# Last down projection, norm and first products of the next stage by halves of 320 tokens, in a two-layer diffusion trunk

### What does this kernel compute?

```python
def swiglu(h, w1, w3, w2):
    return (jax.nn.silu(h @ w1) * (h @ w3)) @ w2          # D_FF = 2816

def trunk_layer(x, cond, lp, ctx):
    mod = (jax.nn.silu(cond) @ lp['mod_w'] + lp['mod_b'])[:, None, :]
    sh1, sc1, g1, shm, scm, gm, sh2, sc2, g2 = jnp.split(mod, N_MOD, axis=-1)
    h = rms_norm(x, lp['norm_ffn1']) * (1.0 + sc1) + sh1
    x = x + 0.5 * g1 * swiglu(h, lp['ffn1_w1'], lp['ffn1_w3'], lp['ffn1_w2'])
    h = rms_norm(x, lp['norm_mix']) * (1.0 + scm) + shm
    out, k_new, v_new, s_new = token_mix(h, lp, ctx)      # h @ w_in ... @ w_out
    x = x + gm * out
    h = rms_norm(x, lp['norm_ffn2']) * (1.0 + sc2) + sh2
    x = x + 0.5 * g2 * swiglu(h, lp['ffn2_w1'], lp['ffn2_w3'], lp['ffn2_w2'])
    return x, k_new, v_new, s_new
# DEPTH = 2 layers for both streams, then one final rms_norm
```

### What was edited?

The last down projection of each feed-forward goes through its 8 outputs twice, first for tokens 0 to 319 and then for tokens 320 to 639, and its accumulators are three pairs of banks instead of two. Squares, sums, ones products, root, reciprocal and norm are made for each half of 320 tokens on its own. The ones products of the first half stand behind the second output of the second half; root, reciprocal and the first two norm chunks of the first half stand among the later additions. The first products of the next stage do the first half of the tokens for all 8 chunks, with the ones products of the second half behind chunk 1, and then the second half. The input projection takes four units as its first products, no longer two. The last block of the output projection is done by halves in the same way. For four first blocks to be split ahead, they lie in buffers 4, 1, 5 and 3, and the last down block in 0 and 2 (it was 2 and 3). The initial norm, and the last squares, are made by halves too.

```diff
--- before.py
+++ after.py
@@ -93,7 +92,7 @@
 
 def down_unit(i, g):
 
-    return (LAST_DOWN if last_down(i) else 4) + g
+    return 2 * g if last_down(i) else 4 + g
 
...
@@ -102,7 +101,50 @@
 
 def down_use(i):
 
-    return NB_FF if last_down(i) else i
+    return NB_FF - 1 if last_down(i) else i + 1
...
+def first_unit(w, c):
+    return 1 + 2 * w if c else 4 + w
+def up_unit(i, w, c):
+    return first_unit(w, c) if isinstance(i, int) and i == 0 else 2 * w + c
+def up_use(i, c):
+    return i if c or isinstance(i, int) and i == 0 else i - 1
+def mix_unit(s, c, use):
+    return (4 + c, 1 + 2 * c, 2 * c)[s] if isinstance(use, int) and use == 0 else 2 * s + c
+OUT_UNITS = ((4, 5), (1, 3), (4, 5), (0, 2))
+OUT_USES = ((3, 3), (4, 3), (4, 4), (4, 4))
+def half_parts(h):
+    return ((0, 0, CTX), (1, CTX, 320)) if h == 0 else ((1, 320, T),)
+def sq_count(st, h, c):
+    if st == 2:
+        return 2 * c + h + 1 if c < 6 else 12 + 2 * h + c - 5
+    return 8 * h + c + 1
+def sum_count(st, h, c):
+    if st == 2:
+        return 2 * (c - 1) + h + 1 if c < 6 else 11 + h
+    return 6 * h + c
 
 
 OUT_BLOCKS = (1, 1, 2)
...
@@ -505,10 +549,22 @@
 
             def sums(l, st):
 
-                for c in range(1, KC - 1):
-                    pool.wait_ge(sq_ready.sem, sq_ready.at(l, 8 * st + c + 1))
-                    pool.tensor_tensor(ssum, sqr[:, 0, :] if c == 1 else ssum, sqr[:, c % 2, :], ALU.add).then_inc(sum_ready.sem, 1)
+                def add(h, c):
+                    lo, hi = HALVES[h]
+                    pool.wait_ge(sq_ready.sem, sq_ready.at(l, 16 * st + sq_count(st, h, c)))
+                    pool.tensor_tensor(ssum[:, lo:hi], sqr[:, 0, lo:hi] if c == 1 else ssum[:, lo:hi], sqr[:, c % 2, lo:hi],
+                                       ALU.add).then_inc(sum_ready.sem, 1)
                     pool.drain()
+                if st == 2:
+                    for c in range(1, 6):
+                        for h in range(2):
+                            add(h, c)
+                    for h in range(2):
+                        add(h, 6)
+                else:
+                    for h in range(2):
+                        for c in range(1, KC - 1):
+                            add(h, c)
 
 
             def load_mod(l, n):
...
@@ -614,7 +670,7 @@
                         wait_k(mk)
                     mh, ml = rhs
                     for p_, (wt, mv) in enumerate(((wh, mh), (wh, ml), (wl, mh))):
-                        for lo, hi in HALVES:
+                        for lo, hi in halves:
                             last = pe.matmul(pair(q)[:, lo:hi], wt[:, wk * P:(wk + 1) * P], mv(mk, lo, hi),
                                              start=start and i == 0 and p_ == 0, stop=stop and i == n - 1 and p_ == 2)
                 return last
@@ -622,15 +678,27 @@
             h_rhs = (lambda k, lo, hi: hh[:, k, lo:hi], lambda k, lo, hi: hl[:, k, lo:hi])
             k8 = [(k, k) for k in range(KC)]
 
-            def square_sums(l, st):
-                pe.wait_ge(sum_ready.sem, sum_ready.at(l, 6 * st + 6))
-                for lo, hi in HALVES:
-                    fp32(pair(0)[:, lo:hi], ones, ssum[:, lo:hi], True, False)
-                pe.wait_ge(sq_ready.sem, sq_ready.at(l, 8 * st + 8))
-                for lo, hi in HALVES:
-                    mm = fp32(pair(0)[:, lo:hi], ones, sqr[:, 1, lo:hi], False, True)
-                mm.then_inc(ss_done.sem, 1)
+            def square_sums(l, st, h):
+                lo, hi = HALVES[h]
+                pe.wait_ge(sum_ready.sem, sum_ready.at(l, 12 * st + sum_count(st, h, 6)))
+                fp32(pair(0)[:, lo:hi], ones, ssum[:, lo:hi], True, False)
+                pe.wait_ge(sq_ready.sem, sq_ready.at(l, 16 * st + sq_count(st, h, 7)))
+                fp32(pair(0)[:, lo:hi], ones, sqr[:, 1, lo:hi], False, True).then_inc(ss_done.sem, 1)
+            def first_products(l, st, units, base):
+                for u in units:
+                    pe.wait_ge(split_full[u].sem, split_full[u].at(l, base(u) + 1))
+                for h in range(2):
+                    for k in range(KC):
+                        pe.wait_ge(h_ready.sem, h_ready.at(l, 16 * st + 8 * h + k + 1))
+                        for q, u in enumerate(units):
+                            mm = chunk_product(q, u, [(k, k)], rhs=h_rhs, start=k == 0, stop=k == KC - 1, halves=HALVES[h:h + 1])
+                            if h and k == KC - 1:
+                                mm.then_inc(unit_done[u].sem, 1)
+                        if l + st and h == 0 and k == 1:
+                            square_sums(l, st, 1)
 
             def modulation_rows(l, n, half):
 
...
@@ -668,24 +736,12 @@
                     for w in range(2):
                         if w and between:
                             between()
-                        u = 2 * w + c
-                        pe.wait_ge(split_full[u].sem, split_full[u].at(l, ubase[u] + i + 1))
+                        u = up_unit(i, w, c)
+                        pe.wait_ge(split_full[u].sem, split_full[u].at(l, ubase[u] + up_use(i, c) + 1))
                         n = 2 * NB_FF * f + 2 * i + c
                         ev_ = sil_ready if w == 0 else gf_ready
                         pe.wait_ge(ev_.sem, ev_.at(l, n))
                         chunk_product(w, u, k8, rhs=h_rhs).then_inc(unit_done[u].sem, 1)
-                def up_first():
...
@@ -706,7 +762,28 @@
                                 mm.then_inc(unit_done[down_unit(i, g)].sem, 1)
                         if o < KC - 1:
                             mm.then_inc(y_done.sem, 1)
-                up_first()
+                def last_down_halves(i):
+                    par = 2 * (i % 2)
+                    for g in range(2):
+                        u = down_unit(i, g)
+                        pe.wait_ge(g_ready.sem, g_ready.at(l, 2 * NB_FF * f + 2 * i + g + 1))
+                        pe.wait_ge(split_full[u].sem, split_full[u].at(l, ubase[u] + down_use(i) + 1))
+                    rhs = (lambda k, lo, hi: gh[:, par + k, lo:hi], lambda k, lo, hi: gl[:, par + k, lo:hi])
+                    for h in range(2):
+                        for o in range(KC):
+                            n = 8 * h + o
+                            pe.wait_ge(acc_used.sem, acc_used.at(l, abase + 8 * i + n - 2))
+                            for g in range(2):
+                                mm = chunk_product(1 + n % 3, down_unit(i, g), [(o, g)], start=g == 0, stop=g == 1, rhs=rhs, halves=HALVES[h:h + 1])
+                                if n == 15:
+                                    mm.then_inc(unit_done[down_unit(i, g)].sem, 1)
+                            if n < 15:
+                                mm.then_inc(y_done.sem, 1)
+                            if h and o == 1 and not (f == 1 and l + 1 == DEPTH):
+                                square_sums(l, 1 if f == 0 else 3, 0)
+                first_products(l, st, [first_unit(w, c) for c in range(2) for w in range(2)], lambda u: ubase[u])
                 if pairs:
                     with pe.Fori(1, 1 + pairs) as i:
                         n = i + (first - 1)
@@ -724,9 +801,7 @@
                         up(i, 0)
                         up(i, 1)
                         down(i - 1)
-                down(NB_FF - 1)
-                if f == 0 or l + 1 < DEPTH:
-                    square_sums(l, 1 if f == 0 else 3)
+                last_down_halves(NB_FF - 1)
 
 
             pe.wait_ge(tables_in, 16)
...
@@ -762,22 +838,14 @@
 
 
                 def project(q, s, c, use):
-                    u = 2 * s + c
+                    u = mix_unit(s, c, use)
                     pe.wait_ge(split_full[u].sem, split_full[u].at(l, un_mix(u) + use + 1))
                     pe.wait_ge(acc_used.sem, acc_used.at(l, ACC_PROJ + q - 1))
                     chunk_product(2 + c, u, k8, rhs=h_rhs).then_inc(unit_done[u].sem, 1)
 
+                first_products(l, 1, [mix_unit(s, c, 0) for s in range(2) for c in range(2)], un_mix)
                 for c in range(2):
-                    pe.wait_ge(split_full[c].sem, split_full[c].at(l, un_mix(c) + 1))
-                for k in range(KC):
-                    pe.wait_ge(h_ready.sem, h_ready.at(l, 8 + k + 1))
-                    for c in range(2):
-                        mm = chunk_product(2 + c, c, [(k, k)], rhs=h_rhs, start=k == 0, stop=k == KC - 1)
-                        if k == KC - 1:
-                            mm.then_inc(unit_done[c].sem, 1)
-                for s in range(1, 3):
-                    for c in range(2):
-                        project(2 * s + c, s, c, 0)
+                    project(4 + c, 2, c, 0)
                 with pe.Fori(1, 3) as i:
                     for s in range(3):
                         for c in range(2):
...
@@ -1104,20 +1172,27 @@
                 pe.wait_ge(oc_lo.sem, oc_lo.at(l, 1))
                 for c in range(2):
```

(191 more changed lines are left out.)

152 lines of the change are left out of this document (76 added, 76 removed).

### What did one profiled run look like?

One profiled execution on the slowest core, in us unless ns is written; L12 is line 12 of the kernel. 1 busy time (PEld: TensorE's weight loads), 2 busy tenths in 40 slices (PEclk: granted clock), 3 DMA queues, 4 the chain that ended last, 5 costly groups with the idle time before them and its releaser, 6 DMA issues.

```text
span 3098.5 us, 59149 instructions
## 1 busy us (share of the span) xinstructions
PE 2913.0 (94%) x25227; PEld 2736.8 (88%) x25227; DVE 1434.2 (46%) x2384; ACT 804.3 (26%) x1167; POOL 241.7 (8%) x285
## 2 busy tenths in 40 slices
PE   6999999898898989999989999998988988999999
PEld 5999999896587889999989999998955878999999
DVE  4333433514676444334354444444156755444444
ACT  3221122323422231221223212113234223212222
POOL 2000000100032100000010000001001311000001
PEclk8999999998898999999999999999989999999999
DMA  7445322121000234453421222122110002221221
GB/s 258 146 139 175 123 95 81 57 67 65 4 7 3 90 115 142 142 172 123 152 82 42 81 81 81 59 77 68 55 55 3 5 16 69 82 71 51 81 81 48
DMA packets 163809, 259.05 MB, mean 84 GB/s; under 512 B 12625, under 2 KB 131721, under 8 KB 163287
## 3 DMA queue, kind: packets, MB, share of 16 engines
q1 hardware_dynamic: 142295, 174.89, 17.5%
q0 software_dynamic: 21376, 82.13, 7.7%
HBM read 253.85 MB, written 3.15 MB: 83 GB/s over the span
## 4 chain that ended last, share of the span: by engine, by line
PE 65%; issue 25%; DVE 4%; ACT 3%; DMA 1%; POOLq 1%; DVEq 1%; POOL 0%; ACTq 0%; SPq 0%
PE ps L618 50%; PE ps L605 12%; PE ps L645 2%; POOLq L511 1%; ACT pexp L1339 1%; ACT pTs L1348 1%; DMA raw<-ffn_w 1%; PE ps L870 1%; DMA mheld<-mod_w 0%; DVE dTJ L1790 0%; DVE dTF L1815 0%; DVE dkbg L1797 0%; DVE PT L1458 0%; DVE dvb L1797 0%; DVE dkdec L1797 0%
## 5 line engine op out<-in xcount | busy, mean ns | idle before, releaser
L618 PE MATMUL ps<-hh,uh 128*128 128x320 f32 x3744 | 863.7, 312 | 54.6 <-DVE hl L1485 44.4
L618 PE MATMUL ps<-hl,uh 128*128 128x320 f32 x3744 | 857.2, 310 | 0.0
L618 PE MATMUL ps<-hh,ul 128*128 128x320 f32 x3744 | 857.2, 310 | 0.0
L618 PEld LDWEIGHTS ps<-hh,uh 128*128 128x128 f32 x3744 | 629.0, 189 | 74.8 <-issue 63.5
L618 PEld LDWEIGHTS ps<-hl,uh 128*128 128x128 f32 x3744 | 630.6, 189 | 0.0
L618 PEld LDWEIGHTS ps<-hh,ul 128*128 128x128 f32 x3744 | 629.8, 189 | 0.0
L1450 DVE TENSOR_TENSOR ul<-raw,uh 128x1024 fp32r<-128x1024 f32 x322 | 390.6, 1234 | 347.2 <-ACT uh L1144 331.3
L1495 DVE SCALAR_TENSOR_TENSOR xT<-ps,modT,xT 128x128 f32<-128x128 f32 x736 | 371.1, 547 | 290.9 <-PE ps L618 288.9
L1144 ACT CAST uh<-raw 128x1024 fp32r<-128x1024 f32 x322 | 323.7, 1045 | 511.5 <-PE ps L618 375.6
L1516 DVE SCALAR_TENSOR_TENSOR PT<-ps,PT 128x640 f32<-128x640 f32 x88 | 72.5, 824 | 683.4 <-PE ps L618 683.4
L618 PE MATMUL ps<-gh,uh 128*128 (+1 forms) x1408 | 322.9, 310 | 4.3 <-DVE xT L1495 4.3
(11 more groups left out here) (247 smaller groups left out, 2339.1 us busy)
## 6 DMA issues: line engine op xcount, KB each, us to landing
raw<-ffn_w SPq DMA_DIRECT2D x264, 512.0 KB
PT<-mod_w POOLq DMA_DIRECT2D x66, 1024.0 KB, 9.2
raw<-w_in SPq DMA_DIRECT2D x40, 512.0 KB
mheld<-mod_w POOLq DMA_DIRECT2D x6, 1024.0 KB, 16.1
raw<-w_out SPq DMA_DIRECT2D x8, 768.0 KB
ub<-mixer_tables POOLq DMA_DIRECT2D x2, 2176.0 KB, 8.9
out<-PT SPq DMA_DIRECT2D x5, 512.0 KB, 3.3
PT<-x_sample SPq DMA_DIRECT2D x4, 512.0 KB, 6.5
```

Source lines behind the costliest of these rows:

```text
L618: last = pe.matmul(pair(q)[:, lo:hi], wt[:, wk * P:(wk + 1) * P], mv(mk, lo, hi), start=start and i == 0 and p_ == 0, stop=stop and i == n ...
```

### How long did it take before?

| | |
|---|---|
| time, median of 3 runs | 3101.78 us (3098.84 to 3102.09) |
| profiled execution, time | 3100.37 us |
| its span in the profile | 3098.5 us |
| mean granted TensorE clock | 0.968 |
| TensorE (PE) busy | 2913.0 us, 94% |
| VectorE (DVE) busy | 1434.2 us, 46% |
| ScalarE (ACT) busy | 804.3 us, 26% |
| GpSimd (POOL) busy | 241.7 us, 8% |
| TensorE on the chain that ended last | 65% (and 25% "issue") |

### Did it help?

Faster: a run takes 1.1% less time than it did.

| | before | after |
|---|---|---|
| time, median of 4 runs each | 3100.31 us (3091.18 to 3102.09) | 3068.33 us (3056.82 to 3074.78) |
| ratio | | 0.989, 95% interval 0.9857 to 0.9923 |
| span of the profiled execution | 3098.5 us | 3067.8 us |
| mean granted TensorE clock | 0.968 | 0.971 |
| PE busy | 2913.0 us | 2913.5 us |

A forecast was written before the change was run, and what follows sets the result against it. TensorE was taken to bound the kernel. Gains of 42 us after feed-forwards, 19 after output projections and 2 to 3 on SiLU, less about 1 per layer for evacuation, made about 60 us: 3043 us, range 3030 to 3064.

The forecast's parts named there:

- TensorE bounds the kernel: Whole kernel: TensorE is busy for 94% of the span and, in the gated halves, stops only where stages join.
- The joints behind the output projection: Two places where the feed-forward follows the output projection: 11.5 - 4.6 + 2.7 us gained at each, 19 us together.
- The joints behind a feed-forward: Three places: each gains 14.9 - 4.6 = 10.3 us, 2.7 of clock and about 1 of an earlier wait; 42 us together.
- The wait left over: After a feed-forward: some 2.5 us of wait stays, beside about 2.1 us of ones products at the full clock.
- VectorE's total work with TensorE's: Last down projection: VectorE's residuals, splits, reciprocal and norm take about 16 us against TensorE's 16, leaving some 2.5 us of wait.
- The clock was to give 2.7 us a joint: Behind the wait, 103 matmuls took 17.75 us against 15.0 at full rate; the 2.7 us lost were to be regained.
- the first of the three: After a feed-forward: 14.9 us from last down product (567.3 us) to next stage's first (582.2), taken for each of three places.
- SiLU waits: After first products: 9.9 us in four waits shrink by 2 to 3 us, as later units end closer together.
- The evacuation of four first blocks: In each layer: evacuating four first blocks instead of two costs about 1 us.
- A way to slower: Last down projection: small VectorE and GpSimd operations fall behind, accumulators come free late, clock falls; 3115 us; slower had chance 0.04.

### Why was the prediction right in kind and too large?

A joint, here, is a stretch from the last down projection of a feed-forward (three times), or the last block of the output projection (twice), to behind the first products of the next stage. Before and after are cut at the same counts of matmuls.

The main cause of the outcome: the change makes the kernel 1.1% faster (3100.3 to 3068.3 us) because the norm between two stages is made for half of the tokens at a time and partly under products. TensorE's wait for it fell from 44.4 to 16.0 us in the span. The five joints became 36.2 us shorter, of which 30.4 us are gaps between matmuls; the span fell by 30.7 us, as 5.5 us were lost elsewhere. With the halves kept but the first half's sum, root, reciprocal and first chunks put behind the last product, the joints were 19.3 us shorter than before and 17.0 us longer than after. So a little more than half of the gain comes from the halves themselves (one reciprocal of 2.15 us on the path instead of two, and the second half's chain under the first products of the first half), and the rest from hiding the first half's chain under the second half's products.

The forecast was 3043 us, about 60 us less than before. The gain was 32 us. Point by point:

- TensorE bounds the kernel, and time is lost at the joints: right. Between the joints little changed; the second feed-forward takes 458.7 us and the next one 404.9 us in both traces.
- The joints behind the output projection: forecast 9.6 us each, measured 9.6 and 9.4. The step is right, and the exact hit is in part luck: 0.8 us of each is a wait for SiLU, which the forecast had counted apart, so like for like it is 8.8 and 8.6. There the second half of each product block lasts 3.5 us and VectorE has no splits to make beside it, so TensorE waits 2.0 us for the norm, and the clock, lower for 10.2 us before, stays full.
- The joints behind a feed-forward: forecast 14 us each, 42 in all, measured 5.9, 6.9 and 4.5. This is the step that failed, 25 of the missing 28 us. In the first of them the time lost beside matmuls at full rate (460 of them at 0.1467 us each) was 18.5 us before, as the forecast had it, and 12.6 us after, not 4.6. Of the 8 us between these two, 4.4 are the wait left over, put too small by so much, and 2.0 the clock; 0.9 is the evacuation of the first blocks, counted apart by the forecast, and the rest is spread over small steps.
  - The wait left over was put at 2.5 us. It is 6.9: steps longer than a matmul's by 0.4 and 0.7 us for accumulators in the first half, 1.7 for the sum of squares, 0.9 for an accumulator behind the reciprocal, 3.3 for the first norm chunk. The forecast compared VectorE's total work with TensorE's, 16 us each, and took equal totals for a small wait. The total was right: from the first product of the last down projection to the first of the next stage VectorE was busy for 15.7 us. But this took 21.0 us, as VectorE stood idle for 3.2 us at one place, while the sum and the ones products were made, and had the reciprocal, the norm and the additions to do at once behind it.
  - What these waits are made of was shown by cutting work. With GpSimd's additions at 32 of 320 columns the wait for the sum vanished and the gaps of such a joint fell by 2.0 to 2.4 us. With two of the weight splits cut to an eighth, two accumulator waits of 1.1 to 1.3 us together vanished, and the wait for the sum grew, so that the gaps fell by 0.3 to 1.0 us. With reciprocal and norm one or two additions earlier in the order and nothing cut, the waits only changed places (8.9 us of gaps against 8.6 in the first joint). With all three edits the gaps fell to 3.9 to 5.6 us from 8.2 to 9.1, and the joint was 4.6 to 5.5 us shorter, which makes 11.0, 12.4 and 9.1 of the 14 us forecast; the rest stays open.
  - The wait for the first norm chunk hangs on the order: with a cheap operation for the reciprocal of the first half at one joint it stayed (a step of 3.25 us against 3.43), since two scalings, two additions, the square and the high part still stood in a fixed order ahead of it. The 1.3 us saved on VectorE (0.85 us and not 2.15) took the wait for an accumulator away instead.
  - The clock was to give 2.7 us a joint. It was still lowered for 6.8, 6.8 and 3.4 us of these joints (13.7, 13.7 and 10.2 before); 17 matmuls of the next stage ran at 0.27 us each in the first of them, 2.0 us more than at full rate.
  - The forecast took the first of the three for all. The third had less to win: it took 83.4 us before and not 86.0, as its eight ones products ran at the full clock (2.42 us and not 4.11) and its wait for the sum was 1.9 us and not 2.7.
- SiLU waits were to shrink by 2 to 3 us: 9.9 to 6.8, right. The evacuation of four first blocks costs 0.9 us in each mixer, near the 1 us forecast.
- A way to slower was named, small operations of VectorE and GpSimd falling behind the half products, with 3115 us for the whole: it exists, but costs some 4 us a joint more than the forecast had left for waits, and not all of the gain.
- Not in the forecast at all: 5.5 us lost outside the joints. Of these 1.7 lie in the mixers, whose code changed only at their first and last weight blocks, and 1.9 at the end, where the clock was lower for 6 us instead of 3; nothing was run that tells whether these belong to the change.

The Trainium skill, page "Perfetto Trace Analysis", section "Optimizing Scalar/DVE Operations", says that breaking up instructions may let work complete sooner where ScalarE and VectorE aren't saturated but cause bubbles elsewhere. The traces agree: VectorE was busy for 46% before and 48% after, and TensorE's wait for the norm fell from 44.4 to 36.2 us with the halves and the first half's chain not hidden, and to 16.0 us with it hidden. Inside the joint, though, VectorE had little idle time left (37.6 us busy of 45), so there the rule's condition hardly held.

What stays open: how much of the loss at the end and in the mixers belongs to the change; the three pairs of accumulators and the four first blocks, which came with the halves and were not undone by themselves; and when the clock falls. In two joints of identical code and with gaps equal to 0.01 us, in two traces, it was lower for 6.8 and 3.4 us in one and for 3.4 and 6.8 us in the other.

### What carries over to other kernels?

Where a chain over several engines is to be hidden under products, add up its members in order, with the other work that stands between them on each engine, and compare this with the products that are left behind its start; equal totals of busy time are no slack. Making the chain for half of the data pays even where the first half's chain is not hidden, here with 19.3 of the 36.2 us won in the joints. Where work in a joint is moved to an earlier place, look at the sum of all its waits and at the clock, not at the one wait that went away. And compare two single traces by their waits first: the clock alone moved joints of the same code by up to 1.5 us.

### What did the runs show of the hardware that was not expected?

- The same code can take 394 to 404 us. The first mixer took 399.9, 400.1, 394.9, 396.4, 399.8, 393.9 and 404.0 us in the traces of the change and its six edits, which leave its code alone (398.9 before), with 61 to 89 us of it at the lower clock: the shortest had the least of this, the longest the most. The second one took 384.9 to 395.7. The feed-forwards, where TensorE never rests, took 458.7 and 404.9 us in all eight. So differences under 10 us between two kernels with such a stage are better read from the trace by parts.
- Equal waits, different clock. At the first joint with 8.6 us of gaps, the longest step 3.4 us, the clock was lowered for 6.8 us in one trace and for 3.4 in another. With the norm earlier, 8.9 us of gaps in smaller pieces, the longest step 1.8 us, it was not lowered at all. Yet with GpSimd's additions and two splits cut as well, the longest step 2.4 us, it was lowered for 3.4 us, and at the joint with the cheap reciprocal, with a step of 3.25 us, it was not.
- A matmul of 320 columns follows the last one after 0.267 us at the lower clock and 0.1467 us at the full one. The Trainium skill, page "TensorE: Matmul & The Clock Gate", Part 1, states for back-to-back matmuls N divided by 1.2 GHz while the clock is low, 267 ns at 320 columns, which the trace agrees with; and N divided by 2.4 GHz plus about 2.5 ns at the full clock, 136 ns at 320 columns. There the trace, in which each matmul has a weight load of its own, shows 147 ns, and the measurement decides.
